# An adaLN mLSTM block: U through five banks, and other places for modulation rows and projection loads

**Profile.** The page is one execution under the profiler, slowest core; times in us unless marked ns, Lnnn a source line. Parts: engine busy times, 40 slices in busy tenths (PEclk is TensorE's granted clock), DMA queues, the critical chain, the costliest instruction groups (busy, mean ns, idle before and its releaser), DMA issues.

```text
span 306.5 us, 3723 instructions; the slowest of 8 cores (301.2 to 306.5 us)
## 1 busy us (share of the span) xinstructions
PE 274.0 (89%) x1350; PEld 218.2 (71%) x1350; DVE 217.8 (71%) x285; ACT 159.6 (52%) x232; POOL 17.6 (6%) x42
## 2 busy tenths in 40 slices
PE   0767788699999999699999999899999999999990
PEld 0644665594478888588888788688888888888880
DVE  0794111199793799989999658879877798778934
ACT  5794325640191553233047374885675557756723
POOL 8002000200230000001000000000000000000000
PEclk9999999978898888788888888998888888889897
DMA  6999999999999999957569999999999999900001
GB/s 174 313 325 340 329 340 342 337 337 328 318 340 288 326 317 356 336 212 222 223 187 276 309 354 326 323 335 343 318 338 341 343 333 327 314 0 0 3 0 68
DMA packets 15234, 83.83 MB, mean 274 GB/s; under 512 B 2380, under 2 KB 2540, under 8 KB 7408
## 3 DMA queue, kind: packets, MB, share of 16 engines
q1 hardware_dynamic: 13968, 81.68, 80.5%
q0 software_dynamic: 960, 1.63, 2.3%
q10 hardware_dynamic: 288, 0.27, 0.3%
HBM read 83.04 MB, written 0.52 MB: 273 GB/s over the span
## 4 chain that ended last, share of the span: by engine, by line
PE 55%; DMA 18%; DVE 12%; SPq 6%; issue 5%; ACT 2%; DVEq 0%
PE W L996 37%; DMA raw<-stream 10%; DMA rest<-ada_rest 8%; PE W L1159 6%; PE W L1188 6%; SPq L362 4%; PE W L1161 3%; DVE acc L711 2%; DVE xnL L823 2%; SPq L379 2%; PE W L1052 1%; DVE PT L811 1%; PE W L1268 1%; DVE mod L935 1%; DVE PLH L830 1%
## 5 line engine op out<-in xcount | busy, mean ns | idle before, releaser
L683 DVE TENSOR_TENSOR low<-raw,high 128x2048 fp32r<-128x2048 f32 x37 | 83.5, 2288 | 14.4 <-ACT high L477 14.4
L477 ACT CAST high<-raw 128x2048 fp32r<-128x2048 f32 x37 | 69.4, 1915 | 17.6 <-PE W L1161 15.1
L996 PE MATMUL W<-high,h2H 128*128 128x512 f32 x88 | 38.5, 437 | 0.8 <-DVE h2L L950 0.8
L996 PE MATMUL W<-low,h2H 128*128 128x512 f32 x88 | 37.5, 426 | 0.0
L996 PE MATMUL W<-high,h2L 128*128 128x512 f32 x88 | 37.4, 426 | 0.0
L1128 PE MATMUL W<-U,xT 128*128 128x256 f32 (+1 forms) x144 | 37.4, 431 | 0.0
L1128 PEld LDWEIGHTS W<-U,xT 128*128 128x128 f32 x144 | 31.6, 219 | 6.0 <-issue 0.5
L711 DVE SCALAR_TENSOR_TENSOR acc<-rest,cact,acc 128x1024 f32<-128x1024 f32 x22 | 28.1, 1278 | 8.5 <-DMA rest<-ada_rest 6.9
L1159 PE MATMUL W<-PLH,xnH 128*128 128x512 f32 x72 | 29.7, 449 | 2.5 <-DVE PLH L830 2.5
L1007 PE MATMUL W<-ident,xn 128*128 128x128 f32 x72 | 11.5, 316 | 12.8 <-DVE xn L738 12.8
L996 PEld LDWEIGHTS W<-high,h2H 128*128 128x128 f32 x88 | 18.7, 213 | 5.0 <-issue 1.6
(11 more groups left out here) (181 smaller groups left out, 424.3 us busy)
## 6 DMA issues: line engine op xcount, KB each, us to landing
raw<-stream SPq DMA_DIRECT2D x49, 1024.0 KB, 16.2
rest<-ada_rest SPq DMA_DIRECT2D x24, 512.0 KB, 23.1
ada<-ada_first SPq DMA_DIRECT2D x8, 1024.0 KB, 25.4
xn<-x SPq DMA_DIRECT2D x9, 512.0 KB, 10.9
gate<-ada_gates SPq DMA_DIRECT2D x4, 1024.0 KB, 5.1
nwb<-norm_w POOLq DMA_DIRECT2D x1, 512.0 KB, 11.4
x_own<-x POOLq DMA_DIRECT2D x2, 256.0 KB, 4.0
fwb<-final_w POOLq DMA_DIRECT2D x1, 512.0 KB, 11.2
```

The source lines that it names most:

```text
L477: nc.scalar.copy(highs[i][:], raws[i][:]).then_inc(w_H, 1)
L683: nc.vector.tensor_tensor(lows[i][:], raws[i][:], highs[i][:].bitcast(F32), ALU.subtract).then_inc(w_L, 1)
L996: ins = nc.tensor.matmul(out_ap, lhs[a], rhs[b], start=first and i == 0, stop=last and i == 2, skip_group_check=True)
```

**Starting point.**

| what | value |
|---|---|
| median of 3 runs | 307.22 us (306.4 to 308.21) |
| the profiled execution | 308.46 us |
| its span, slowest core | 306.5 us (cores: 301.2 to 306.5) |
| PE busy | 274.0 us, 89% |
| DVE busy | 217.8 us, 71% |
| ACT busy | 159.6 us, 52% |
| moved by DMA | 83.84 MB, mean 274 GB/s |
| chain that ended last | PE 55%, DMA 18%, DVE 12% |

**Task.**

```
mod = silu(c) @ ada_w + ada_b
sh1, sc1, g1, sh2, sc2, g2 = split(mod, 6)
h = rms_norm(x) * (1 + sc1) + sh1
q, k, v, o, gates = split(h @ w_in, ...)       # 4 heads, 128 wide (q, k), 256 wide (v)
hc = mlstm(q, k, v, log_i, log_f)              # decayed causal attention with a normalizer
hc = rms_norm(hc) * norm_w
x = x + g1 * ((hc * sigmoid(o)) @ w_out)
h = rms_norm(x) * (1 + sc2) + sh2
gate, up = split(h @ w_gate_up, 2)             # 2816 wide each
x = x + g2 * ((silu(gate) * up) @ w_down)
return rms_norm(x) * final_norm_w
```

**Patch.** U goes through five banks (6, 7, 2, 3, 1) in place of two. The transposed decay rows go behind the sixth k-tile of the output gates (they were behind the fifth). Seven modulation rows stand ahead of the slots (they were ten); 1, 3, 1 and 3 stand behind the pairs of slots 0, 1, 2 and 4 (they were 2, 3 and 4 behind 0, 1 and 4); one stands ahead of each eviction of the sums from 2 to 6 (they were two ahead of 2, 4 and 6); and 2, 2, 2 and 1 stand behind the four low parts of the output projection (they were two behind the first). Three loads of the output projection move behind later rows, and gate pieces 2 and 3 move behind WOUT+2 and the first three loads of the feed-forward part.

```diff
-ROWS_AFTER = 4
+ROWS_AFTER = 5
...
-ROWS_TURN, ROWS_FIRST = 5, 10
-ROWS_WITH = {0: 2, 1: 3, 4: 4}
+ROWS_TURN, ROWS_FIRST = 5, 7
+ROWS_WITH = {0: 1, 1: 3, 2: 1, 4: 3}
+ROWS_SUMS = {2: 1, 3: 1, 4: 1, 5: 1, 6: 1}
+ROWS_LOWS = (2, 2, 2, 1)
...
+LOADS_BEHIND = {17: WOUT, 20: WOUT + 1, 23: WOUT + 3}
...
-U_BANK = (6, 7)
+U_BANK = (6, 7, 2, 3, 1)
...
             for n in range(NREST):
                 rest(n)
-                if n in (RESTS + 1, RESTS + 3, RESTS + 7):
-                    load(WOUT + (n - RESTS) // 2)
+                if n in LOADS_BEHIND:
+                    load(LOADS_BEHIND[n])
             for i in range(WV, WV + 4):
                 load(i)
-            for j in range(4):
+            for j in range(2):
                 gate_piece(j)
             load(WOUT + 2)
-            for i in range(FF, NITEM):
+            for i in range(FF, FF + 3):
+                load(i)
+            for j in range(2, 4):
+                gate_piece(j)
+            for i in range(FF + 3, NITEM):
                 load(i)
...
             for d in range(KD):
                 act.wait_ge(u_mm, d + 1)
-                nc.scalar.copy(U[:, d, :], B[U_BANK[d % 2]][:]).then_inc(u_act, 1)
+                nc.scalar.copy(U[:, d, :], B[U_BANK[d % len(U_BANK)]][:]).then_inc(u_act, 1)
...
-                if d in (2, 4, 6):
-                    add_rests(2)
+                add_rests(ROWS_SUMS.get(d, 0))
                 f_sum(d)
             for i in range(4):
                 low(WOUT + i)
-                if i == 0:
-                    add_rests(2)
+                add_rests(ROWS_LOWS[i])
...
             def u_tile(d):
                 wait_raw(pe, WK + d // 4)
-                if d >= 2:
-                    wait_u(pe, d - 2)
+                if d >= len(U_BANK):
+                    wait_u(pe, d - len(U_BANK))
```

More of the change, by code:

```diff
@@ L1089, in u_tile @@
                 wait_raw(pe, WK + d // 4)
-                if d >= 2:
-                    wait_u(pe, d - 2)
+                if d >= len(U_BANK):
+                    wait_u(pe, d - len(U_BANK))
                 w = raws[WK + d // 4][:].rearrange("p (h n) -> p h n", h=NH)
                 for h in range(NH):
-                    ins = nc.tensor.matmul(as_heads(B[U_BANK[d % 2]][:])[:, :, h, :], w[:, h, d % 4 * P:(d % 4 + 1) * P],
+                    ins = nc.tensor.matmul(as_heads(B[U_BANK[d % len(U_BANK)]][:])[:, :, h, :], w[:, h, d % 4 * P:(d % 4 + 1) * P],
                                            qT[:, h, :].rearrange("p (a b) -> p a b", a=2), start=True, stop=True,
```

**Outcome.** New time over old: 1.0184, so slower.

The changed kernel takes 312.79 us (median of 4 runs, 311.91 to 313.53) where the kernel before takes 307.44 us beside it. The ratio is 1.0184, 95% interval 1.0139 to 1.023: slower, by 5.35 us.

What follows compares the result with a forecast made beforehand. The prediction took the matrix engine (PE) to bound the kernel: 7.8 us won ahead of the end of the sums, 12.5 lost behind it, 1 to 1.5 given back by clock, so 3.3 us slower, 310.5 us; range 306.0 to 314.5.

Steps and rivals of the forecast that it cites:

- U and the sums would gain 7.8 us: Ahead of the end of the sums: U's shorter waits and the vanished PLH wait together win 7.8 us.
- the 148 that was forecast: The sums, which ended at 155.6 us, should end at about 148 us.
- The term for U: U ahead of the output gates: with five banks the output gates start about 5.8 us sooner.
- The wait for PLH: In the sums: PE's 2.51 us wait for PLH nearly vanishes, since three late rows leave DVE's work ahead of the slots.
- The clock ahead of the end of the sums: Ahead of the sums' end: a busier PE loses a little in clock, taken off the gain; no separate size given.
- the pieces would land 19 and 22.5 us behind the sums: The last two gate pieces, issued behind WOUT+2 and three projection loads, land near 167 and 170.5 us.
- the first gated head would come 12.5 us later: Behind the sums' end: 12.5 us lost; first gated head at about 178 us, before at 173.3; PE idles some 12.
- 5.2 MB were counted: Loads from the end of the sums: 0.95 + 1.30 + 1.48 MB in 14 us, the rest at 295 GB/s, about 19 us.
- a better clock after the idle: Behind PE's idle: a better granted clock gives back 1 to 1.5 us.
- a way to the other side: Loads and pieces land some 8 us sooner, DVE meets its rows without a wait, early gain stays: about 301 us.

**Why the direction of the prediction held, and its sizes were short.**

The main cause of the measured 5.35 us: two gate pieces of 1 MB are asked for only at the end of the weighted sums and behind it, when the output projection and the gated heads already hang on DVE, which meets their rows in program order. DVE waits 9 to 11 us for the first of them and PE some 15 us for DVE. With the loads of the two pieces taken away and all rows left in place, the kernel took 301.74 us where the changed one took 310.03 and the one before 304.31 on the same chip, so the wait is worth 8.3 us. It is not the 2 MB less to read: of the stages only the one that held the wait became shorter (31.7 us to 23.2), and the 110 us behind it stayed (110.1 and 109.9).

- The prediction said that U and the sums would gain 7.8 us. They gained 9.7 (mean of the cores, 155.8 to 146.1); that the slowest core's end, 148.36, is near the 148 that was forecast is luck: U brought less than forecast, the clock more, and that core began U 1.8 us later than the slowest core before. The term for U was too large: it was set at 5.8 us, and the rows that it was read from give 3.9 (the wait of 2.62, and 48 products in 7.40 us where three times 2.05 is 6.15). It brought 4.1. The wait for PLH brought 2.6 us, as priced.
- The clock ahead of the end of the sums was priced with the wrong sign, as a small loss. PE had the sums' products done 2.7 us sooner, with a mean granted clock in the sums of 0.90 on the slowest core, where it was 0.82 before. Why the clock was higher is not shown.
- On another chip, where the clock is near 1 in the sums, it is DVE that sets their end: with the late rows put back among the evictions (and the pieces' loads put back too) they ended at 151.0 on the mean, with the rows among the lows at 146.0. Of these 5 us, 3.7 lie in the sums themselves. So part of the earlier end is bought there with the rows that cost later.
- It said that the pieces would land 19 and 22.5 us behind the sums, and that the first gated head would come 12.5 us later relative to them than before. The mechanism is the one seen; the size was 14.8 us. Piece 2 landed 21.3 us behind the sums on the slowest core (169.6 against 148.4), and these 2.3 us are most of the miss, for behind the landing all went as forecast (11.3 us to the gated head, 11 forecast). The rate was not what failed: the forecast comes to 274 GB/s, and 292 were moved on this core, 303 on the mean of the cores. What failed is the amount: 5.2 MB were counted up to the landing of piece 2, and 6.2 MB were moved on this core, 6.3 on the mean, about what the four loads and both pieces hold. Which transfers took the extra megabyte is not shown.
- Of the 14.8 us some 6 are no wait at all: with the wait taken away the interval was 23.2 us, where the kernel before has 17.3 (on another chip). Seven rows among the lows instead of two are five more of 1.3 us, which the prediction had in its sum.
- It gave 1 to 1.5 us back by a better clock after the idle. Just behind the idle the opposite is seen: PE restarts at 0.50, and the stretch from the gated head to the second normalization became 1.4 us longer. The feed-forward part then became 2.2 us shorter. The net, 0.8 us, is near the forecast by luck. That the idle gives something back is not borne out: on a second chip the part from the first sum of `mod2` to the end takes 106.2 us behind an idle of some 17 us and 106.1 behind one of 4, and on a third 110.1 us behind 15 us and 109.9 behind 6 to 7.
- Its range held and its central 310.5 us was 2.3 us low. The prediction named a way to the other side, about 301 us, if the pieces landed 8 us sooner. That is what the kernel without their loads imitates, and it did end under the kernel before, by 2.6 us (304.31 to 301.74 on its chip) rather than 6.

The two obvious single culprits are out. With the order of the loads alone undone (all four pieces ahead of WOUT+2 again) the kernel stayed at 1.027 of the one before, since piece 3 still had to wait for 28 rows, and WOUT+2 then waited behind it (18.2 us on ACT). The added rows alone cost some 6 us in that stage, not 15. It is the rows' place, which delays both the issue and DVE; with both rows and issue order put back and U's banks and the early rows kept, the kernel took 296.33 us against 299.17 (0.9906, 0.9869 to 0.9943). The late rows and the new order of the loads alone, on the early part of before, cost 14.4 us (1.0486). What stays open: the two parts multiplied give about 1.04, and the changed kernel measured 1.018 and 1.019, but it did not run on the chip where the parts did. Some of this is seen in the sums: with the late rows added to the early part they ended 5.0 us sooner, with the late rows alone they ended at 154.9, where the kernel with its late rows as before and only U's banks changed has 154.6. The rest is not settled. Rows put back with the new issue order were not tried.

U's banks alone won nothing (1.0024, 0.9989 to 1.006): PE came to the output gates 5.0 us earlier than in a kernel of the same chip with two banks, waited in the sums 11.5 us for DVE, whose ten rows stand ahead of the slots, and ended them 0.3 us earlier.

**What to carry to other kernels.**

When background work is moved later, follow the chain of permission: here a load could be issued only after rows that the move itself put behind the critical point, so the work and its data were late together, and reordering the queue only passed the wait to another load. Price a deferred piece of work at the place where it lands, by what the engine there releases next, not by its duration. A faster producer was worth nothing here until the next engine in line was relieved, so test the parts of such a change in pairs as well as alone.

**What the runs showed of the hardware.**

The same kernel before took 307.44, 299.17 and 304.31 us on three chips; the mean granted clock of its cores was 0.86 to 0.90 in the profile of the first, near 0.96 on the second and some 0.90 and 0.94 on the two dies of the third. In the dense stages of the first chip the granted clock stands at 0.81 of 2.4 GHz for long stretches, as on all eight cores from 145 to 155 us in the kernel before; ten microseconds earlier, from 135 to 140 us, the same sums ran at 0.96 to 1.00. The Trainium skill ("TensorE: Matmul & The Clock Gate", Part 1) names such a level, 13/16, as a current limit that a die falls to when several of its cores run dense products; the level of 0.81 agrees, but on the second chip, with the late part put back, all eight cores ran the stretch from 200 to 290 us at 0.99 to 1.00, with PE busy for 83 to 86 of the 90 us.

After 15 us without products PE was granted 0.50, that is the 1.2 GHz level, and kept it into its next products: between 180 and 185 us the clock was still 0.50, in the next 5 us 0.88. The feed-forward part that follows had a slightly higher clock than before in the kernel with the idle stretch, on six of the eight cores (0.83 to 0.85 became 0.88 to 0.90 from 200 to 290 us; cores 2 and 3 had 0.90 and then 0.89). Core 0 of the kernel before:

```profile
225.00:250.00 25.00, 25.00 (x101) 20.65 (x100) 20.47 (x14) 15.23 (x13) 0.00 (x0) 0.85 1.00 342
250.00:275.00 25.00, 25.00 (x103) 20.74 (x102) 19.67 (x14) 17.97 (x15) 0.00 (x0) 0.85 0.67 208
```

and of the changed kernel:

```profile
225.00:250.00 25.00, 25.00 (x105) 20.64 (x104) 19.36 (x13) 16.20 (x14) 0.00 (x0) 0.89 1.00 334
250.00:275.00 25.00, 25.00 (x105) 20.66 (x105) 20.43 (x15) 15.77 (x14) 0.00 (x0) 0.89 0.60 206
```

Over 100 us behind the hole this is worth about 2 us of the table above. The other runs speak against the idle stretch as its cause: on the second and third chips the same part took as long behind 15 to 17 us of idle as behind 4 to 7 us (106.2 and 106.1 us, 110.1 and 109.9 us). What does cause it is not shown.
